# Second chunk of the first FFN's down products in seven products in place of eight, with its hidden tiles fetched in pairs

## The chip, the cores and the metric

One Trainium2 chip; the program runs on 8 cores, each with one eighth of the 1024 tokens as its own. The time is that of the slowest core in microseconds of the device.

## What is computed

A block of a language model and a pooling block behind it, in f32. The change lies in the first feed-forward network (FFN), whose reference is, cut to what matters:

```python
D_MODEL = 1024; SEQ = 1024; D_FF = 2816
def swiglu(h, w_gate, w_up, w_down):
    return (jax.nn.silu(h @ w_gate) * (h @ w_up)) @ w_down
...
x = x + 0.5 * swiglu(rmsnorm(x, ffn1_norm[l]), ffn1_w_gate[l], ffn1_w_up[l], ffn1_w_down[l])
```

Every core computes this first FFN for all 1024 tokens (its result feeds retention and attention over the whole sequence); from the mixing on, each core mostly treats its own 128 tokens and 16 before them.

## The kernel before

**Layout.** Features lie on the 128 partitions, tokens along the free axis. The hidden size 2816 is 22 tiles of 128 (`FT`), the model size 8 tiles (`KT`). A product that must be exact to f32 is three products of parts (`three`, L589 to L593): the high part of the weights by the high and by the low part of the operand, and the low part of the weights by the high part. The high part is a copy by ScalarE (`hi`, L1090 for weights; `split_hi`, L1148 for hidden tiles), the low part the difference, by VectorE (`lo`, L1492; `split_lo`, L1601).

**Up products.** For each hidden tile from the third on, gate and up make one block product of 2 x 2 by 2 x 2 blocks in seven products in place of eight (`product`, `PRODUCTS`; sums of blocks of weights by VectorE L1538, of tokens once at the start). Parts of the sums are kept by ScalarE (`keep`, L1129) and joined by VectorE (L1580). The hidden tile goes to DRAM (`store_hidden`, L505), since the on-chip memory can't hold all.

**Down products.** `CHUNKS = ((0, 4), (4, 6), (10, 6), (16, 6))`: the 22 hidden tiles are summed in four chunks of 4, 6, 6 and 6. In a chunk, TensorE goes over the 8 output tiles m (a group each), the chunk's hidden tiles and the two halves of 512 tokens; VectorE then adds half of the group to the residual `xt` (evacuation, L1722) and signals `group_read`. A group's two PSUM banks of 8 come free for the group four later. Hidden tiles come back from DRAM (`load_hidden`, L518) into the tiles T1 and T2 by turns, and are split under the chunk before. For the second chunk that is done under the first: at step m of the first chunk ScalarE does `hi` of the weights three units on, then `split_hi`; VectorE does `lo`, `split_lo`, evacuation m. Weights have 4 slots for their parts (`W`) and 3 for what is loaded (`R1`), so a unit's parts are made three units ahead.

**Queues.** The order on each engine is the program's, written out by hand; each engine waits on semaphores in that order. SyncE (SP) issues all the DMAs named here. Behind the last up product it loads the residual in 8 tiles (L522), stores the last hidden tile (L505, after `hidden_done` of all 22) and, since T1 and T2 must be free, waits for that store to land before it loads tile 4 into T1. Tiles `acc` and `rstd` are scratch of the up products (the up value, and the factor of the norm), out of use from the last hidden tile on.

## Time and profile before

| | us |
|---|---|
| median of 2 runs | 1192.03 (1191.54 to 1192.53) |
| the profiled execution, its own time | 1192.03 |
| its span, slowest core | 1190.2 |
| spans of the 8 cores | 1184.5 to 1190.2 |
| first chunk, on that core | 437.51 to 481.03 |
| second chunk | 481.03 to 546.3 |

The span runs from the first to the last instruction of a core; the execution's own time holds the start and the end around it as well. Lines as L518 are those of the kernel before. PE is TensorE, DVE VectorE, ACT ScalarE, POOL GpSimd, SP SyncE. In a row of a timeline stand the start and the duration in us, engine, line, operation, what it writes and reads with shapes, and in brackets the idle time ahead of it and who ended it. In a row of windows stand the length, then for each engine the busy time and the instructions, then the granted clock of TensorE as a share of 2.4 GHz, the share of the DMA engines and GB/s.

### The profile page before, as it was taken

The numbers are of one execution on the slowest core, as the hardware profiler recorded it, in microseconds if no ns is written. First come the engines' busy times: TensorE is split into PE (matmuls) and PEld (weight loads), VectorE is DVE, ScalarE is ACT, GpSimd is POOL, SyncE is SP. The second block draws the span as 40 slices with busy tenths as digits, with TensorE's granted clock in tenths as the row PEclk, the third lists the DMA queues.
The fourth block names the chain that finished last, engine by engine and source line by source line (L and its number), as shares of the span: only waits on it lengthen the run. The fifth ranks groups of instructions, "written<-read, shape, count | busy, mean of one in ns | idle before, by whom it ended". The sixth has DMA issues, their size and how long they took to land.

```text
span 1190.2 us, 15733 instructions; the slowest of 8 cores (1184.5 to 1190.2 us)
## 1 busy us (share of the span) xinstructions
PE 1177.5 (99%) x6480; PEld 1023.5 (86%) x6480; DVE 632.7 (53%) x862; ACT 390.6 (33%) x616; POOL 89.8 (8%) x83
## 2 busy tenths in 40 slices
PE   8999999999999999999999999999999999999997
PEld 7878888888888888888888888978888999999997
DVE  4997666666666655533335564255389332221063
ACT  4953333433333332222113410233065433000123
POOL 0000000000000000000002331030100431000100
PEclk9999999999999999999999999999999999999999
DMA  8533132231313185422312231254025875878872
GB/s 252 188 106 106 53 107 66 94 96 64 107 53 124 53 258 164 157 89 93 107 40 66 66 130 41 94 179 114 21 83 164 260 256 165 272 265 259 274 240 75
DMA packets 48368, 160.75 MB, mean 135 GB/s; under 512 B 5784, under 2 KB 7192, under 8 KB 48168
## 3 DMA queue, kind: packets, MB, share of 16 engines
q1 hardware_dynamic: 45360, 153.06, 39.8%
q10 hardware_dynamic: 2936, 6.67, 2.1%
q8 instruction: 52, 0.85, 0.3%
q14 instruction: 20, 0.16, 0.0%
HBM read 144.06 MB, written 12.06 MB: 131 GB/s over the span
## 4 chain that ended last, share of the span: by engine, by line
PE 91%; DVE 4%; DMA 2%; issue 1%; SPq 1%; ACT 1%; POOL 0%; DVEq 0%; POOLq 0%; ACTq 0%
PE ps L591 19%; PE ps L593 19%; PE ps L592 19%; PE ps L676 18%; PE ps L685 2%; PE ps L687 2%; PE ps L686 2%; PE ps L936 1%; DMA opf<-in_x 1%; PE ps L885 1%; PE ps L819 1%; DMA raw<-in_w_dk 1%; PE ps L693 1%; PE ps L694 1%; PE ps L695 1%
## 5 line engine op out<-in xcount | busy, mean ns | idle before, releaser
L591 PE MATMUL ps<-op,wa 128*128 128x512 f32 x592 | 230.6, 390 | 2.1 <-DVE wa L1535 1.5
L592 PE MATMUL ps<-op,wa 128*128 128x512 f32 x592 | 230.3, 389 | 0.0
L593 PE MATMUL ps<-op,wa 128*128 128x512 f32 x592 | 230.3, 389 | 0.0
L591 PEld LDWEIGHTS ps<-op,wa 128*128 128x128 f32 x592 | 111.1, 188 | 26.6 <-DVE wa L1535 2.0
L593 PEld LDWEIGHTS ps<-op,wa 128*128 128x128 f32 x592 | 111.1, 188 | 23.3
L592 PEld LDWEIGHTS ps<-op,wa 128*128 128x128 f32 x592 | 111.1, 188 | 22.9
L1090 ACT ACTIVATE w_hi<-raw 128x768 fp32r<-128x768 f32 (+2 forms) x55 | 48.8, 897 | 158.4 <-PE ps L593 104.1
L1722 DVE SCALAR_TENSOR_TENSOR xt<-ps,xt 128x1024 f32<-128x1024 f32 x32 | 39.1, 1222 | 91.6 <-PE ps L593 91.6
L1129 ACT ACTIVATE kept<-ps 128x512 f32<-128x512 f32 x80 | 47.6, 596 | 95.5 <-PE ps L593 95.5
L1492 DVE TENSOR_TENSOR w_lo<-raw,w_hi 128x768 fp32r<-128x768 f32 (+2 forms) x54 | 63.4, 1178 | 24.8 <-ACT w_hi L1090 24.7
L591 PE MATMUL ps<-hd,w_hi 128*128 128x512 f32 x192 | 74.7, 389 | 0.0
L592 PE MATMUL ps<-hd,w_hi 128*128 128x512 f32 x192 | 74.7, 389 | 0.0
L593 PE MATMUL ps<-hd,w_lo 128*128 128x512 f32 x192 | 74.7, 389 | 0.0
L1556 DVE TENSOR_TENSOR wa<-waf,wa 128x2048 fp32r<-128x2048 f32 x20 | 45.8, 2292 | 48.9 <-ACT wa L1107 48.8
L591 PE MATMUL ps<-hd_even,w_hi 128*128 128x512 f32 x160 | 62.2, 389 | 0.0
L592 PE MATMUL ps<-hd_even,w_hi 128*128 128x512 f32 x160 | 62.2, 389 | 0.0
L593 PE MATMUL ps<-hd_even,w_lo 128*128 128x512 f32 x160 | 62.2, 389 | 0.0
L1134 ACT ACTIVATE gate_hidden<-gate_hidden 128x512 f32<-128x512 f32 x40 | 25.3, 632 | 89.9 <-DVE gate_hidden L1585 89.9
L685 PE MATMUL ps<-w_hi,r 128*128 128x512 f32 (+1 forms) x144 | 52.9, 367 | 0.0
L686 PE MATMUL ps<-w_lo,r 128*128 128x512 f32 (+1 forms) x144 | 52.6, 366 | 0.0
L687 PE MATMUL ps<-w_hi,r 128*128 128x512 f32 (+1 forms) x144 | 52.6, 365 | 0.0
L2064 POOL COPY xq<-xt 128x144 f32<-128x144 f32 x8 | 2.4, 304 | 649.4 <-DVE xt L1722 649.4
(318 smaller groups left out, 2223.4 us busy)
## 6 DMA issues: line engine op xcount, KB each, us to landing
hidden_spill<-T SPq DMA_DIRECT2D x22, 512.0 KB, 8.5
raw_up<-in_w_gate SPq DMA_DIRECT2D x20, 512.0 KB, 6.6
raw_up<-in_w_up SPq DMA_DIRECT2D x20, 512.0 KB, 7.6
raw<-in_w_down SPq DMA_DIRECT2D x26, 384.0 KB, 3.8
T<-hidden_spill SPq DMA_DIRECT2D x18, 512.0 KB, 4.8
raw_more<-in_w_up SPq DMA_DIRECT2D x10, 512.0 KB, 4.8
raw_late<-in_w_gate SPq DMA_DIRECT2D x9, 512.0 KB, 4.7
raw_late<-in_w_up SPq DMA_DIRECT2D x9, 512.0 KB, 4.8
```

The lines of the kernel that those rows point to most:

```text
L591: pe.matmul(dst, w[0], x_hi, start=first, stop=False, skip_group_check=True)
L592: pe.matmul(dst, w[0], x_lo, start=False, stop=False, skip_group_check=True)
L593: return pe.matmul(dst, w[1], x_hi, start=False, stop=last, skip_group_check=True)
L676: mm = pe.matmul(bank(n)[:, 0:cols.stop - cols.start], raw_of(u)[:, w0 + i], x[:, k, cols], start=start and i == 0, stop=stop and i == len ...
L685: pe.matmul(cols, hi, w_hi[:, slots, k], start=k == 0, stop=False, skip_group_check=True)
L686: pe.matmul(cols, hi, w_lo[:, slots, k], start=False, stop=False, skip_group_check=True)
L687: return pe.matmul(cols, lo, w_hi[:, slots, k], start=False, stop=k == KT - 1, skip_group_check=True)
L1090: act.activation(w_hi[:, i % W, 0:k], raw_of(u)[:, 0:k], ACT.Copy).then_inc(sem["weights_hi"], 1)
L1129: act.activation(kept[:, i], ps[:, 4 * (f % 2) + (0, 2, 0, 0)[i]], ACT.Copy).then_inc(sem["product_kept"], 1)
L1492: dve.tensor_tensor(w_lo[:, i % W, 0:k], raw_of(u)[:, 0:k], w_hi[:, i % W, 0:k].bitcast(F32), ALU.subtract).then_inc(sem["weights_lo"], 1)
L1556: dve.tensor_tensor(flat[1], src, flat[0].bitcast(F32), ALU.subtract).then_inc(sem["up_lo"], 1)
L1722: dve.scalar_tensor_tensor(out=xt[:, m], in0=slot(n), scalar=0.5, in1=xt[:, m], op0=ALU.mult, op1=ALU.add).then_inc(sem["group_read"], 1)
```

## The change

The second chunk (`SC = 1`, hidden tiles 4 to 9) is computed as four block products, one for each pair of output tiles p and p + 4 (`PAIRS`): 2 x 2 blocks of weights (output tile of the pair by half of the chunk, `SK` = 3 hidden tiles) by 2 x 2 blocks of hidden values (half of the chunk by half of the tokens), in the same seven products as the up part, each over 3 tiles. For that

- the six hidden tiles are loaded as three pairs (4 + i, 7 + i) (`load_hidden_pair`): pair 0 into `acc` and `rstd`, issued ahead of the last store; pair 1 into T1 and T2, when the last store has landed; pair 2 into `acc` and `rstd` again, when the high and low parts of pair 0 are done;
- VectorE makes four sums of halves for each pair (`hidden_token_sums`), ScalarE and VectorE the parts of the two blocks and of the four sums (`hidden_blocks_hi`, `hidden_sums_hi` and `_lo`), pair i in steps 2i and 2i + 1 of the first chunk; the first pair of output tiles needs all three pairs;
- of each pair's weights four sums are made (`weight_sums`), for the first pair in step 5 of the first chunk;
- ScalarE keeps four partial results a pair (`keep_down`), VectorE adds eight halves into `xt` (`add_pair`);
- the hidden tiles of the third chunk are split inside the four pairs, those of the fourth in the third chunk as before; two tiles of the third chunk lie elsewhere (`hd_fifth`, `hd_sixth`).

```diff
 PRODUCTS = ((A11, B11, 0, True), (S1A, T1B, 2, True), (S2A, T2B, 0, False), (S4A, B22, 2, False), (A12, B21, 1, True), (S3A, T3B, 0, False),
             (A22, T4B, 3, True))
 NP = len(PRODUCTS)
+
+SC, PAIRS, SK = 1, 4, 3
...
+        def hidden_stage(i):
+
+            if i == 1:
+                return (T1, rest_in[0], 48), (T2, rest_in[1], 48)
+            return (acc, tile_in[1], 80 + 8 * i), (rstd, tile_in[2], 64 + 8 * i)
...
+            def load_hidden_pair(i):
+                if i == 0:
+                    sp.wait_ge(sem["hidden_done"], FT)
+                elif i == 1:
+                    for f in range(2):
+                        sp.wait_ge(hidden_stored[f], 16 * FT // 2)
+                else:
+                    sp.wait_ge(sem["hidden_lo"], CHUNKS[SC][0] + 2)
+                    sp.wait_ge(sem["block_lo"], 2 * KT + 2)
+                for f, (dst, done, _) in zip((CHUNKS[SC][0] + i, CHUNKS[SC][0] + SK + i), hidden_stage(i)):
+                    sp.wait_ge(hidden_stored[f % 2], 16 * (f // 2 + 1))
+                    sp.dma_start(dst[:], spill[f]).then_inc(done, 16)
...
+            load_hidden_pair(0)
             store_hidden(FT - 1)
-            for u in (*range(6, U["rq"]), *range(U["rv"], U["rv"] + 2), *range(U["rq"], U["rv"]), *range(U["rv"] + 2, len(UNITS))):
-                c, m = (u - 6) // KT + 1, (u - 6) % KT
-                if c < len(CHUNKS) and m < CHUNKS[c][1]:
-                    load_hidden(CHUNKS[c][0] + m)
+            load_hidden_pair(1)
+            load(6)
+            load(7)
+            load_hidden_pair(2)
+            pairs_at, third = U["f1_down1"], U["f1_down2"]
+            load(pairs_at + 1)
+            load(pairs_at + 3)
+            for p in range(1, PAIRS):
+                load(pairs_at + 4 * p + 1)
+                load(pairs_at + 4 * p + 3)
+                load_hidden(CHUNKS[2][0] + 2 * p - 2)
+                load_hidden(CHUNKS[2][0] + 2 * p - 1)
...
+            def down_pair(p):
+
+                u, n, here_ = U["f1_down1"] + 4 * p, N["f1_down1"] + 2 * p, 4 * (FT - 2 + p)
+                pe.wait_ge(sem["group_read"], n - 2)
+                if p == 0:
+                    pe.wait_ge(sem["block_lo"], 2 * KT + 2 * SK)
+                    pe.wait_ge(sem["hidden_lo"], CHUNKS[SC][0] + 2 * SK)
+                for i, (weight, operand, bank_, first) in enumerate(PRODUCTS):
+                    if i in (0, 1, 6):
+                        wait_split(pe, u + (1, 2, 0, 0, 0, 0, 3)[i])
+                    if i in (2, 3, 5):
+                        pe.wait_ge(sem["product_kept"], here_ + (0, 0, 1, 2, 0, 3)[i])
+                    e, at_k = ENTRY[weight]
+                    s = place[u + e] % W
+                    for k in range(SK):
+                        mm = three(ps[:, 4 * (p % 2) + bank_], (w_hi[:, s, at_k + k], w_lo[:, s, at_k + k]), hidden_op[operand][:, 0, k],
+                                   hidden_op[operand][:, 1, k], first and k == 0, k == SK - 1)
+                    mm.then_inc(sem["product_done"], 1)
...
+            def hidden_blocks_hi(i):
+
+                (a_, a_in, a_count), (b_, b_in, b_count) = hidden_stage(i)
+                act.wait_ge(sem["product_done"], NP * FT)
+                act.wait_ge(sem["hidden_done"], FT)
+                act.wait_ge(a_in, a_count)
+                act.activation(hidden_first[:, 0, i], a_[:, 0:512], ACT.Copy).then_inc(sem["block_hi"], 1)
+                act.wait_ge(b_in, b_count)
+                act.activation(hidden_blocks[:, :, 0, i], b_[:].rearrange("p (h n) -> p h n", h=2), ACT.Copy).then_inc(sem["block_hi"], 1)
+
+            def hidden_sums_hi(i):
+
+                act.wait_ge(sem["token_sums"], 4 * KH + 4 * (i + 1))
+                act.activation(hidden_sums[:, :, 0, i], hidden_raw[:, :, 1, i], ACT.Copy).then_inc(sem["hidden_hi"], 2)
+
+            def keep_down(p, i):
+
+                act.wait_ge(sem["product_done"], NP * (FT + p) + (1, 2, 3, 6)[i])
+                if p:
+                    act.wait_ge(sem["joined"], 4 * (FT - 2) + 7 * (p - 1) + (1, 2, 3, 7)[i])
+                act.activation(kept_down[:, i], ps[:, 4 * (p % 2) + (0, 2, 0, 0)[i]], ACT.Copy).then_inc(sem["product_kept"], 1)
...
+                    if c == 0 and m < 2 * SK:
+                        (hidden_sums_hi if m % 2 else hidden_blocks_hi)(m // 2)
                     hi(u)
...
+            def hidden_token_sums(i):
+
+                (a_, a_in, a_count), (b_, b_in, b_count) = hidden_stage(i)
+                t1_, t2_, t3_, t4_ = (hidden_raw[:, j, 1, i] for j in range(4))
+                (a_l, a_r), (b_l, b_r) = ((x[:, 0:512], x[:, 512:]) for x in (a_, b_))
+                dve.wait_ge(sem["product_done"], NP * FT)
+                dve.wait_ge(a_in, a_count)
+                dve.wait_ge(b_in, b_count)
+                dve.tensor_tensor(t3_, b_r, a_r, ALU.subtract).then_inc(sem["token_sums"], 1)
+                dve.tensor_tensor(t1_, a_r, a_l, ALU.subtract).then_inc(sem["token_sums"], 1)
+                dve.wait_ge(sem["token_sums"], 4 * KH + 4 * i + 1)
+                dve.tensor_tensor(t2_, a_l, t3_, ALU.add).then_inc(sem["token_sums"], 1)
+                dve.wait_ge(sem["token_sums"], 4 * KH + 4 * i + 3)
+                dve.tensor_tensor(t4_, b_l, t2_, ALU.subtract).then_inc(sem["token_sums"], 1)
+
+            def hidden_blocks_lo(i):
+
+                (a_, _, _), (b_, _, _) = hidden_stage(i)
+                dve.wait_ge(sem["block_hi"], 2 * KT + 2 * i + 1)
+                dve.tensor_tensor(hidden_first[:, 1, i], a_[:, 0:512], hidden_first[:, 0, i].bitcast(F32), ALU.subtract).then_inc(sem["block_lo"], 1)
+                dve.wait_ge(sem["block_hi"], 2 * KT + 2 * i + 2)
+                dve.tensor_tensor(hidden_blocks[:, :, 1, i], b_[:].rearrange("p (h n) -> p h n", h=2), hidden_blocks[:, :, 0, i].bitcast(F32),
+                                  ALU.subtract).then_inc(sem["block_lo"], 1)
+
+            def hidden_sums_lo(i):
+
+                dve.wait_ge(sem["hidden_hi"], CHUNKS[SC][0] + 2 * (i + 1))
+                dve.wait_ge(sem["token_sums"], 4 * KH + 4 * (i + 1))
+                dve.tensor_tensor(hidden_sums[:, :, 1, i], hidden_raw[:, :, 1, i], hidden_sums[:, :, 0, i].bitcast(F32),
+                                  ALU.subtract).then_inc(sem["hidden_lo"], 2)
+
+            def weight_sums(p):
+
+                first, second = U["f1_down1"] + 4 * p + 1, U["f1_down1"] + 4 * p + 3
+                s2, s4, s1, s3 = (down_sums[:, j] for j in range(4))
...
+                dve.wait_ge(raw_in[raw_slot(second)], 16 * raw_rank[second])
+                dve.tensor_tensor(s1, raw_of(second)[:, 0:SK], raw_of(second)[:, SK:2 * SK], ALU.add).then_inc(sem["up_sums"], 1)
+                dve.wait_ge(raw_in[raw_slot(first)], 16 * raw_rank[first])
+                dve.tensor_tensor(s3, raw_of(first)[:, 0:SK], raw_of(second)[:, 0:SK], ALU.subtract).then_inc(sem["up_sums"], 1)
+                dve.wait_ge(sem["up_sums"], at_ + 1)
+                dve.tensor_tensor(s2, s1, raw_of(first)[:, 0:SK], ALU.subtract).then_inc(sem["up_sums"], 1)
+                dve.wait_ge(sem["up_sums"], at_ + 3)
+                dve.tensor_tensor(s4, raw_of(first)[:, SK:2 * SK], s2, ALU.subtract).then_inc(sem["up_sums"], 1)
...
+                if c == SC:
+                    dve.wait_ge(sem["group_read"], KT)
+                    for p in range(PAIRS):
+                        u = U["f1_down1"] + 4 * p
+                        lo(u)
+                        add_pair(p, 0)
+                        add_pair(p, 1)
+                        if p + 1 < PAIRS:
+                            weight_sums(p + 1)
+                        if p != 2:
+                            split_lo(CHUNKS[2][0] + min(2 * p, 4))
+                        add_pair(p, 2)
+                        lo(u + 1)
+                        add_pair(p, 3)
+                        add_pair(p, 4)
+                        lo(u + 2)
+                        if p != 2:
+                            split_lo(CHUNKS[2][0] + min(2 * p, 4) + 1)
+                        add_pair(p, 5)
+                        add_pair(p, 6)
+                        lo(u + 3)
+                        add_pair(p, 7)
+                    dve.wait_ge(sem["joined"], 4 * (FT - 2) + 7 * PAIRS)
+                    continue
...
-                    lo(u)
-                    if c + 1 < len(CHUNKS) and m < CHUNKS[c + 1][1]:
-                        split_lo(CHUNKS[c + 1][0] + m)
+                    if m != 5:
+                        lo(u)
+                    if c == 0 and m < 2 * SK:
+                        if m % 2 == 0:
+                            hidden_token_sums(m // 2)
+                        else:
+                            hidden_blocks_lo(m // 2)
+                            hidden_sums_lo(m // 2)
+                        if m == 5:
+                            weight_sums(0)
+                    if m == 5:
+                        lo(u)
+                    if c == 2 and m < CHUNKS[3][1]:
+                        split_lo(CHUNKS[3][0] + m)
```

VectorE, first chunk, steps 0 to 2, in the kernel before (hd are the parts of the second chunk's hidden tiles, T_55 and T_56 are T1 and T2, xt with group_done the evacuations):

```order
L1492 TENSOR_TENSOR w_lo<-raw,w_hi 128x512 [waits weights_hi]
L1601 TENSOR_TENSOR hd<-T_55,hd 128x1024 [waits hidden_hi]
L1722 SCALAR_TENSOR_TENSOR xt<-ps,xt 128x1024 [waits x_in0,group_done]
L1492 TENSOR_TENSOR w_lo<-raw,w_hi 128x512 [waits weights_hi]
L1601 TENSOR_TENSOR hd<-T_56,hd 128x1024 [waits hidden_hi]
L1722 SCALAR_TENSOR_TENSOR xt<-ps,xt 128x1024 [waits x_in1,group_done]
L1492 TENSOR_TENSOR w_lo<-raw,w_hi 128x512 [waits weights_hi]
L1601 TENSOR_TENSOR hd<-T_55,hd 128x1024 [waits hidden_hi]
L1722 SCALAR_TENSOR_TENSOR xt<-ps,xt 128x1024 [waits x_in2,group_done]
```

The same steps in the changed kernel (hidden_raw are the sums, hidden_first and hidden_blocks the parts of the blocks, hidden_sums those of the sums):

```order
L1643 TENSOR_TENSOR w_lo<-raw,w_hi 128x512 [waits weights_hi]
L1762 TENSOR_TENSOR hidden_raw<-rstd,acc 128x512 [waits tile_in2,tile_in1,product_done]
L1763 TENSOR_TENSOR hidden_raw<-acc 128x512
L1765 TENSOR_TENSOR hidden_raw<-acc,hidden_raw 128x512 [waits token_sums]
L1767 TENSOR_TENSOR hidden_raw<-rstd,hidden_raw 128x512 [waits token_sums]
L1981 SCALAR_TENSOR_TENSOR xt<-ps,xt 128x1024 [waits x_in0,group_done]
L1643 TENSOR_TENSOR w_lo<-raw,w_hi 128x512 [waits weights_hi]
L1773 TENSOR_TENSOR hidden_first<-acc,hidden_first 128x512 [waits block_hi]
L1775 TENSOR_TENSOR hidden_blocks<-rstd,hidden_blocks 128x2x512 [waits block_hi]
L1782 TENSOR_TENSOR hidden_sums<-hidden_raw,hidden_sums 128x4x512 [waits token_sums,hidden_hi]
L1981 SCALAR_TENSOR_TENSOR xt<-ps,xt 128x1024 [waits x_in1,group_done]
L1643 TENSOR_TENSOR w_lo<-raw,w_hi 128x512 [waits weights_hi]
```

Between two evacuations there stood one hidden tile's low part; there now stand four sums, or three low parts of 512, 1024 and 2048 elements, and evacuation 0 is behind the first sums.

VectorE, steps 4 and 5 of the first chunk, in the changed kernel (down_sums are the weight sums; the low part `w_lo<-raw,w_hi 128x768` at the end is that of the first weights the second chunk uses):

```order
L1767 TENSOR_TENSOR hidden_raw<-rstd,hidden_raw 128x512 [waits token_sums]
L1981 SCALAR_TENSOR_TENSOR xt<-ps,xt 128x1024 [waits x_in4,group_done]
L1773 TENSOR_TENSOR hidden_first<-acc,hidden_first 128x512 [waits block_hi]
L1775 TENSOR_TENSOR hidden_blocks<-rstd,hidden_blocks 128x2x512 [waits block_hi]
L1782 TENSOR_TENSOR hidden_sums<-hidden_raw,hidden_sums 128x4x512 [waits token_sums,hidden_hi]
L1796 TENSOR_TENSOR down_sums<-raw 128x384 [waits raw_in0,hidden_lo,block_lo]
L1798 TENSOR_TENSOR down_sums<-raw 128x384 [waits raw_in2]
L1800 TENSOR_TENSOR down_sums<-down_sums,raw 128x384 [waits up_sums]
L1802 TENSOR_TENSOR down_sums<-raw,down_sums 128x384 [waits up_sums]
L1643 TENSOR_TENSOR w_lo<-down_sums,w_hi 128x768 [waits weights_hi]
L1981 SCALAR_TENSOR_TENSOR xt<-ps,xt 128x1024 [waits x_in5,group_done]
L1643 TENSOR_TENSOR w_lo<-raw,w_hi 128x768 [waits weights_hi]
```

In the kernel before, one low part of weights and one of a hidden tile stood between evacuations 4 and 5; there now stand eight operations, and the low part of the first weights (the last row) follows evacuation 5.

ScalarE, first chunk, steps 0 to 2 in the kernel before:

```order
L1090 ACTIVATE w_hi<-raw 128x512 [waits raw_in0,hidden_lo]
L1148 ACTIVATE hd<-T_55 128x1024 [waits product_done,rest_in0]
L1090 ACTIVATE w_hi<-raw 128x512 [waits group_done,raw_in1]
L1148 ACTIVATE hd<-T_56 128x1024 [waits product_done,rest_in1]
L1090 ACTIVATE w_hi<-raw 128x512 [waits group_done,raw_in2]
L1148 ACTIVATE hd<-T_55 128x1024 [waits product_done,rest_in0]
```

and in the changed kernel:

```order
L1267 ACTIVATE hidden_first<-acc 128x512 [waits hidden_done,tile_in1,product_done,hidden_lo]
L1269 ACTIVATE hidden_blocks<-rstd 128x2x512 [waits tile_in2]
L1198 ACTIVATE w_hi<-raw 128x512 [waits raw_in0]
L1274 ACTIVATE hidden_sums<-hidden_raw 128x4x512 [waits token_sums]
L1198 ACTIVATE w_hi<-raw 128x512 [waits group_done,raw_in1]
L1267 ACTIVATE hidden_first<-T_55 128x512 [waits rest_in0,hidden_done,product_done]
L1269 ACTIVATE hidden_blocks<-T_56 128x2x512 [waits rest_in1]
L1198 ACTIVATE w_hi<-raw 128x512 [waits group_done,raw_in2]
L1274 ACTIVATE hidden_sums<-hidden_raw 128x4x512 [waits token_sums]
```

The high part of the weights (L1090 before, L1198 now) stood ahead of the hidden tile in each step, and now stands behind it. TensorE's first product of the second chunk reads `hidden_first` and waits for hidden_lo, weights_lo, block_lo and group_read together.

SyncE, around the last store, before:

```order
L522 DMA xt<-in_x 128x1024 [waits product_done] x3
L505 DMA hidden_spill<-T_56 128x1024 [waits hidden_done]
L518 DMA T_55<-hidden_spill 128x1024 [waits hidden_stored1,hidden_stored0]
L482 DMA raw<-in_w_down 128x512 [waits weights_lo]
L518 DMA T_56<-hidden_spill 128x1024 [waits hidden_stored1,hidden_stored0]
L482 DMA raw<-in_w_down 128x512 [waits weights_lo]
```

and now:

```order
L591 DMA xt<-in_x 128x1024 [waits product_done] x3
L587 DMA acc<-hidden_spill 128x1024 [waits hidden_stored0,hidden_done]
L587 DMA rstd<-hidden_spill 128x1024 [waits hidden_stored1]
L560 DMA hidden_spill<-T_56 128x1024 [waits hidden_done]
L587 DMA T_55<-hidden_spill 128x1024 [waits hidden_stored1,hidden_stored0]
L587 DMA T_56<-hidden_spill 128x1024 [waits hidden_stored0]
L537 DMA raw<-in_w_down 128x512 [waits weights_lo] x2
L587 DMA acc<-hidden_spill 128x1024 [waits hidden_stored0,block_lo,hidden_lo]
L587 DMA rstd<-hidden_spill 128x1024 [waits hidden_stored1]
```

The two loads into `acc` and `rstd` stand between the residual's last loads and the store.

## Rows read from the trace of the kernel before

**Rows 1.** Page, head and part 1.
```profile
span 1190.2 us, 15733 instructions; the slowest of 8 cores (1184.5 to 1190.2 us)
...
PE 1177.5 (99%) x6480; PEld 1023.5 (86%) x6480; DVE 632.7 (53%) x862; ACT 390.6 (33%) x616; POOL 89.8 (8%) x83
```

**Rows 2.** Windows over the first and the second chunk: length, busy us (instructions), clock, DMA.
```profile
437.50:481.00 43.50, 43.50 (x193) 36.04 (x192) 20.65 (x21) 10.64 (x13) 0.00 (x0) 1.00 0.61 198
481.00:546.30 65.30, 65.30 (x289) 54.05 (x288) 26.99 (x26) 12.70 (x14) 0.00 (x0) 1.00 0.36 117
```

**Rows 3.** Timeline of TensorE, the first product of either chunk: start, us.
```profile
437.51 0.39 PE L591 MATMUL ps<-hd_even,w_hi 128*128 128x512 f32 x1
...
481.03 0.39 PE L591 MATMUL ps<-hd,w_hi 128*128 128x512 f32 x1
```

**Rows 4.** SyncE's DMA issues around the last store; then landing times, L522's last two and L505's.
```profile
434.41 2.09 SPq L522 DMA_DIRECT2D xt<-in_x  x3
441.00 0.33 SPq L505 DMA_DIRECT2D hidden_spill<-T  x1
449.68 0.33 SPq L518 DMA_DIRECT2D T<-hidden_spill  x1
...
DMA to landing us min/median/max: 12.0/12.2/12.5
...
DMA to landing us min/median/max: 8.6/8.6/8.6
```

**Rows 5.** Timeline of VectorE in the first chunk, around its longest idle time.
```profile
440.89 0.68 DVE L1492 TENSOR_TENSOR w_lo<-raw,w_hi 128x512 fp32r<-128x512 f32 x1
454.85 1.22 DVE L1601 TENSOR_TENSOR hd<-T,hd 128x1024 fp32r<-128x1024 f32 x1 [13.28 <-ACT hd L1148]
```

**Rows 6.** Groups by line and form, 200 to 560 us: count, busy us, mean ns, idle before.
```profile
L1556 DVE TENSOR_TENSOR wa<-waf,wa 128x2048 fp32r<-128x2048 f32 x12 | 27.5, 2293 | 33.7 <-ACT wa L1107 33.7
L1107 ACT ACTIVATE wa<-waf 128x1024 fp32r<-128x1024 f32 x22 | 23.2, 1053 | 0.0
L1722 DVE SCALAR_TENSOR_TENSOR xt<-ps,xt 128x1024 f32<-128x1024 f32 x17 | 20.7, 1220 | 38.6 <-PE ps L593 38.6
...
L1538 DVE TENSOR_TENSOR waf<-raw_up 128x512 f32<-128x512 f32 x22 | 14.1, 684 | 0.0
...
L1492 DVE TENSOR_TENSOR w_lo<-raw,w_hi 128x768 fp32r<-128x768 f32 x13 | 12.3, 948 | 0.0
...
L1090 ACT ACTIVATE w_hi<-raw 128x768 fp32r<-128x768 f32 x13 | 10.8, 841 | 50.1 <-PE ps L593 50.1
...
L1492 DVE TENSOR_TENSOR w_lo<-raw,w_hi 128x512 fp32r<-128x512 f32 x8 | 5.3, 684 | 0.3 <-ACT w_hi L1090 0.3
...
L1090 ACT ACTIVATE w_hi<-raw 128x512 fp32r<-128x512 f32 x8 | 4.7, 619 | 0.0
```

**Rows 7.** Timeline of VectorE in the up products: start to start of its operations.
```profile
383.77 1.28 DVE L1538 TENSOR_TENSOR waf<-raw_up 128x512 f32<-128x512 f32 x2
384.97 0.69 DVE L1538 TENSOR_TENSOR waf<-waf,raw_up 128x512 f32<-128x512 f32 x1
385.69 0.69 DVE L1538 TENSOR_TENSOR waf<-raw_up,waf 128x512 f32<-128x512 f32 x1
...
390.32 2.29 DVE L1556 TENSOR_TENSOR wa<-waf,wa 128x2048 fp32r<-128x2048 f32 x1 [2.81 <-ACT wa L1107]
392.53 0.69 DVE L1556 TENSOR_TENSOR wa<-raw_up,wa 128x512 fp32r<-128x512 f32 x1
```

**Rows 8.** Timeline of TensorE behind its longest gap.
```profile
780.04 0.47 PE L591 MATMUL ps<-r,w_hi 128*128 128x512 f32 x1 [1.88 <-DVE w_lo L1492]
...
783.97 0.42 PE L592 MATMUL ps<-r,w_hi 128*128 128x512 f32 x1
```

**Rows 9.** Page, part 6: DMA issues, count, KB each, median us to landing.
```profile
T<-hidden_spill SPq DMA_DIRECT2D x18, 512.0 KB, 4.8
```

143 lines of the change are left out of this document (120 added, 23 removed).

## Prediction

> **What bounds the kernel now.** I read the page first. TensorE is busy for 1177.5 of 1190.2 us [rows 1], so a saving counts only where TensorE does less, and a delay only where TensorE stands still. The profiled execution took 1192.03 us, 1.8 above its span; 1192.03 is also the median of the runs shown, so the sum is made on either without a correction. Then the windows over the two chunks: in both TensorE is busy for the whole window at a granted clock of 1.00 [rows 2]. Its timeline gives the price of a product: the first chunk has 8 x 4 x 2 x 3 = 192 products, and its first starts at 437.51, that of the second chunk at 481.03 [rows 3], so one costs 43.52 / 192 = 0.2267 us start to start. (The 0.39 us of a row is a pipelined duration, not its price.) Last, what VectorE and ScalarE do under the first chunk, because the change puts the preparation of the seven products there. VectorE works for only 20.65 of 43.5 us [rows 2], but its idle time is one hole, 13.28 us before 454.85 [rows 5], in which the hidden tiles are still on their way from DRAM. That hole is what the change must be read against: free time before the data is there is of no use to it.
>
> **Removed.** The second chunk had 8 x 6 x 2 x 3 = 288 products of 512 columns; it now has 4 pairs x 7 products x 3 tiles x 3 = 252. 36 x 0.2267 = 8.2 us less, all on the engine that sets the end. The Trainium skill ("TensorE: Matmul & The Clock Gate", section "Back-to-back issue gap") gives 215.7 ns for such a spacing when isolated and about 131 ns sustained. By the first figure the saving would be an estimated 7.8 us, by the second 4.7; the 192 starts of this trace bear out neither exactly, lie near the first, and the measurement decides.
>
> **When the hidden tiles come.** The first pair of tiles (4 and 7) is now issued where the last store stood, 441.00 in the trace, and the store behind it [rows 4]. The queue is not empty there: the last two residual loads (issued at 435.1 and 435.9, inside the row of three from 434.41) need 12.0 and 12.5 us, so the last lands at 448.4, and the store issued at 441.00 lands 8.6 us later, at 449.6. Each piece of 512 KB comes 1.2 to 1.3 us behind the one before it. The first tile takes the store's place, 449.6, and the second lands at 450.9. I take 450.9; the bounds are 445.8 (4.8 us from issue, the median of a load on a quiet queue [rows 9]) and 453.9 (12.5 us, what the longest-waiting residual needed, from an issue at 441.4).
>
> **What VectorE has to do after that.** Start to start, by [rows 6, 7]: 0.60 us for 512 elements a partition (383.77 to 384.97 is two of them), 0.72 if it waits for the operation just before, 2.21 for 2048 (390.32 to 392.53). For 1024 I take 1.14 (1.22 less the 0.08 by which neighbours overlap), for 768 0.87, for 384, which no row shows, 0.47 on the same line (bounds 0.34, half of a 512 row, and 0.68, all of it). Per pair of tiles: four token sums 2.5, low parts 0.60 + 1.14 + 2.21 = 3.95. ScalarE: 0.61 for 512, 0.84 for 768, 1.05 for 1024, so 2.0 for 2048. A hand-over costs 0.1.
>
> The walk, in the order that both engines now have. ScalarE's high parts of the first weights used to stand ahead of the hidden tiles, and now stand behind them: it copies tile 7 from 451.0, unit 3 at 452.0, and VectorE's low part of unit 3 runs 452.65 to 453.3. TensorE needs it at 437.51 + 72 x 0.2267 = 453.8; just in time. Token sums to 455.85, evacuation of group 0 to 457.0. Now VectorE waits for the first time: ScalarE copies the 2048 sums (455.95 to 457.95) and only then unit 4 (to 458.45), so the low part of unit 4 is ready at 459.2, when TensorE wants it (459.3). Low parts of pair 0 and evacuation 1: 464.3. Unit 5: 464.9 (wanted 464.7). Token sums of the second pair, whose landing is no issue (store landed at 452.2 and about 5 us [rows 9], long before 464.9): 467.4. Evacuation 2: 468.6. The same wait for ScalarE again, 1.6 us, unit 6 at 470.8 (wanted 470.4). Low parts and evacuation 3: 475.9. Unit 7: 476.5. So TensorE ends the first chunk at 482.05 instead of 481.03, 1.0 late. VectorE still has to do, ahead of what the first product of the new chunk waits for: token sums (to 479.0), evacuation 4 (480.2), low parts of pair 2 (484.1), four weight sums (486.15), ScalarE's copy of them (487.1), the low part of that (488.15), evacuation 5 (489.3), and the low part of the first weights (490.2). Evacuation 5 is waited for too, since the first pair takes the banks of groups 4 and 5. TensorE starts the second chunk at 490.3 instead of 481.03: 9.2 us late, 8.2 of them in one gap. Bounds: with the landing at 445.8 and no waits for ScalarE, 9.2 - 5.1 - 3 = about 1; with 453.9, 12.2.
>
> **The clock after the gap.** TensorE has one longer gap in this trace, 1.88 us, and the products behind it run at half clock: ten starts from 780.04 to 783.97 take 3.93 us where 10 x 0.2267 = 2.27 would be due [rows 8], that is 1.2 GHz instead of 2.4 for about 1.7 us of loss. A gap four times as long should do no less. I take 1.7; bounds 0 (no fall) and 3.4 (twice the row). The Trainium skill (same page, "Why this matters for your kernels") warns against idle gaps of some microseconds between bursts of matmuls because the clock then drops back; by that rule the fall is certain here, by the row it is likely, and the price is the row's.
>
> **Inside the four pairs.** One pair is 63 x 0.2267 = 14.3 us of TensorE. VectorE has four low parts (3 x 0.87 + 0.47 = 3.1), eight half adds of 512 (4.8), four weight sums (2.0) and two splits (2.3): 12.2 us. ScalarE, at the prices above, 3 x 0.84 + 0.5 + 4 x 0.61 + 2 x 1.05 = 7.6. Both fit. The tightest place is the third weights: its slot is free after product 6 (12.24 + 0.2 into the pair), ScalarE finishes the kept part and the copy at 13.85, VectorE gets to it behind the last adds at 14.65 and ends at 15.6; TensorE wants it at 14.28 + 2.04 = 16.3. 0.7 us to spare, so 0; bounds 0 and 3.2 (each of some 15 operations 0.1 dearer: 1.5 - 0.7 = 0.8 a pair). What is stored and loaded otherwise has the same bytes and is asked for later than before; third and fourth chunk keep their order; 0.
>
> **Sum.** -8.2 + 9.2 + 1.7 = +2.7. 1192.0 + 2.7 = 1194.7 us.
>
> **Rivals.** (a) The saving arrives whole: 1192.0 - 8.2 = 1183.9. For it speaks that VectorE is at half load under the first chunk; against it, that half is the hole of 13.28 us before the data. It needs the preparation to end 9 us sooner than the rows give. 5%. (b) The preparation is late by less: the first pair lands some 3 to 4 us sooner (its issue stands beside a queue whose loads take 4.8 us when it is quiet), or ScalarE's waits shrink. Late by 4 to 6, the clock falls or not: -8.2 + 5 + 0 to 1.7, about 1189.7. 22%. (c) The other side, slower yet: the pair loop is bound by VectorE. Its place is the third weights of each pair, its price what 15 operations are dearer than 0.05 each (the 0.7 of slack over 15); at 0.1, 4 x 0.8 = 3.2 on top of the sum, 1197.9. For it speaks that 12.2 of 14.3 us leaves little for hand-overs; against it, that the up products have the same pattern of kept parts, sums and low parts, and TensorE is busy for 99% of the span [rows 1]. 13%. (d) The clock falls for longer than the row shows, or loads land late in most cores: +1.7 to +3 on the sum, about 1197. 10%.
>
> **How the numbers follow.** Forecast 50%: 1194.7, with 1192 to 1196.5 as its own range. The range for 8 in 10 takes in most of (b), (c) and (d): 1187.5 to 1198.0; left out are (a) and the ends. A measurement of this kernel tells about 2%, 24 us, from no change. Every case here lies within that: faster 0.01, same 0.98, slower 0.01.
>
> **What would show it.** In the profile of the changed kernel: 252 products in the second chunk; TensorE's first gap of several microseconds right behind the first chunk, ended by VectorE's low part of weights, of about 8 us; some ten products at half clock behind it; VectorE without a break of over 2 us between 453 and 490; no gap of TensorE between the pairs; the first chunk 43.5 to 44.5 us long, the second, from its first product, 57.1 + 1.7. The forecast is wrong if the gap is under 5 us, if the first pair of tiles lands before 448, or if gaps stand inside the pairs.

## The result, and the profile after

The changed kernel takes 1196.65 us (median of 41 executions, 1194.27 to 1372.33), the kernel before 1192.21 (40 executions). The ratio is 1.0057, with a 95% interval of 1.0035 to 1.0078: slower by 4.2 to 9.3 us, 6.8 in the middle, where +2.7 (1.0023) was forecast. Of the executions under 1200 us (26 of the changed kernel, 28 of the kernel before) the medians are 1195.5 and 1191.6, +3.9; the others have a lower mean granted clock on some cores (in the profiled one for 160 us at 0.81), which is a subject of the experiments.

The page after, head and part 1, against [rows 1]: TensorE has 36 products fewer and 5.1 us less busy time, VectorE 36 us more.

```profile
span 1192.9 us, 15797 instructions; the slowest of 8 cores (1188.3 to 1211.6 us)
## 1 busy us (share of the span) xinstructions
PE 1172.4 (98%) x6444; PEld 1017.6 (85%) x6444; DVE 669.0 (56%) x925; ACT 409.1 (34%) x643; POOL 89.9 (8%) x83
```

Cores 6 and 7 of this execution are at 0.81 from 789 to 949 us, so all rows below are core 2's (span 1192.9). SyncE's issues, which answer to [rows 4], and ScalarE's first copies from the landed tiles:

```profile
441.11 0.33 SPq L587 DMA_DIRECT2D acc<-hidden_spill  x1
441.49 0.63 SPq L587 DMA_DIRECT2D rstd<-hidden_spill  x1
442.16 0.72 SPq L560 DMA_DIRECT2D hidden_spill<-T  x1
```

```profile
449.90 0.63 ACT L1267 ACTIVATE hidden_first<-acc 128x512 fp32r<-128x512 f32 x1 [13.88 <-DMA acc<-hidden_spill]
451.12 1.06 ACT L1269 ACTIVATE hidden_blocks<-rstd 128x1024 fp32r<-128x1024 f32 x1 [0.59 <-DMA rstd<-hidden_spill]
```

Tile 7 is copied from 451.12; the walk had 451.0. VectorE, from its hole of 11.65 us (13.28 in [rows 5]) to the last thing TensorE waits for:

```profile
452.74 0.69 DVE L1643 TENSOR_TENSOR w_lo<-raw,w_hi 128x512 fp32r<-128x512 f32 x1 [11.65 <-ACT w_hi L1198]
...
458.52 0.69 DVE L1643 TENSOR_TENSOR w_lo<-raw,w_hi 128x512 fp32r<-128x512 f32 x1 [1.43 <-ACT w_hi L1198]
...
469.98 0.69 DVE L1643 TENSOR_TENSOR w_lo<-raw,w_hi 128x512 fp32r<-128x512 f32 x1 [1.43 <-ACT w_hi L1198]
...
485.57 0.56 DVE L1802 TENSOR_TENSOR down_sums<-raw,down_sums 128x384 f32<-128x384 f32 x1
487.03 0.96 DVE L1643 TENSOR_TENSOR w_lo<-down_sums,w_hi 128x768 fp32r<-128x768 f32 x1 [0.91 <-ACT w_hi L1198]
487.91 1.22 DVE L1981 SCALAR_TENSOR_TENSOR xt<-ps,xt 128x1024 f32<-128x1024 f32 x1
489.04 0.95 DVE L1643 TENSOR_TENSOR w_lo<-raw,w_hi 128x768 fp32r<-128x768 f32 x1
```

After the data came it stands still only three times. Twice, for 1.43 us, it waits for a ScalarE copy of weights that is behind the copy of the sums, four times as large; the third time, for 0.91 us, for ScalarE's copy of the weight sums that it has just made itself. TensorE, whose first product of the second chunk stood at 481.03 [rows 3], starts it at 490.14 and is at half clock behind the gap, as in [rows 8]:

```profile
490.14 0.77 PE L673 MATMUL ps<-hidden_first,w_hi 128*128 128x512 f32 x1 [7.92 <-DVE w_lo L1643]
490.70 0.63 PE L674 MATMUL ps<-hidden_first,w_hi 128*128 128x512 f32 x1
491.13 0.63 PE L675 MATMUL ps<-hidden_first,w_lo 128*128 128x512 f32 x1
...
495.33 0.40 PE L673 MATMUL ps<-hidden_sums,w_hi 128*128 128x512 f32 x1
495.56 0.39 PE L674 MATMUL ps<-hidden_sums,w_hi 128*128 128x512 f32 x1
```

A product costs 0.43 from start to start there, 0.23 behind it. Windows of the first chunk, the gap and the rest of the second chunk, against [rows 2]: the granted clock is 0.54 around the gap and 1.00 again after it, and TensorE has no further idle time, so none between the pairs.

```profile
434.60:486.50 51.90, 47.52 (x207) 38.02 (x205) 34.22 (x40) 14.76 (x18) 0.00 (x0) 0.99 0.52 174
486.50:496.00 9.50, 5.86 (x15) 4.68 (x16) 7.34 (x8) 2.98 (x5) 0.00 (x0) 0.54 0.43 134
496.00:547.00 51.00, 51.00 (x225) 42.03 (x224) 39.41 (x58) 24.62 (x34) 0.00 (x0) 1.00 0.32 100
```

One thing there was in no step of the prediction. The price of a product depends on which tile it reads:

```profile
506.44 0.39 PE L674 MATMUL ps<-hidden_sums,w_hi 128*128 128x512 f32 x1
506.67 0.39 PE L675 MATMUL ps<-hidden_sums,w_lo 128*128 128x512 f32 x1
506.90 0.39 PE L673 MATMUL ps<-hidden_first,w_hi 128*128 128x512 f32 x1
507.13 0.39 PE L674 MATMUL ps<-hidden_first,w_hi 128*128 128x512 f32 x1
...
508.53 0.39 PE L674 MATMUL ps<-hidden_first,w_hi 128*128 128x512 f32 x1
508.76 0.39 PE L675 MATMUL ps<-hidden_first,w_lo 128*128 128x512 f32 x1
509.00 0.39 PE L673 MATMUL ps<-hidden_sums,w_hi 128*128 128x512 f32 x1
```

The nine products of `hidden_first` take 509.00 - 506.90 = 2.10, 0.2333 each, and those of `hidden_sums` ahead of them 0.2267. `hidden_first` and `hd_fifth` (third chunk) lie over `xq`. In the third chunk the 48 products of `hd_fifth` cost 0.2333 each, the 48 of `hd_sixth`, which come right behind them, 0.2300, and all others 0.2267.

From the starts of the four chunks on each core (before: 43.52, 65.28, 65.28 and 65.28 us on all eight, 239.4 in all), over the eight cores of the profiled execution:

| stage | before | after, mean (spread) | difference | forecast |
|---|---|---|---|---|
| first chunk to the second's start | 43.52 | 53.13 (51.96 to 54.10) | +9.6 | +9.2 |
| second chunk, products | 65.28 | 57.5 | -7.8 | -8.2 |
| second chunk, half clock | 0 | 1.9 (1.3 to 2.5) | +1.9 | +1.7 |
| third chunk | 65.28 | 65.76 | +0.5 | 0 |
| fourth chunk | 65.28 | 65.28 | 0 | 0 |
| sum | 239.4 | 243.6 (242.2 to 244.8) | +4.2 | +2.7 |

The 57.5 is what the second chunk takes in a run below that has no half clock. On four of the eight cores TensorE already waits 0.4 to 1.1 us in the first chunk, for the low part of unit 3; on core 2 it doesn't.

### The profile page after: what moved, and what is told of

Read it like the earlier page. It is cut to its first block, busy times and chain, and to the rows that moved or that the text cites. A ratio compares the mean times of both kernels' runs of the same rounds, so it can differ in the third digit from the quotient of the medians.

```text
span 1211.6 us, 15797 instructions; the slowest of 8 cores (1188.3 to 1211.6 us)
## 1 busy us (share of the span) xinstructions
PE 1192.5 (98%) x6444; PEld 1035.8 (85%) x6444; DVE 669.5 (55%) x925; ACT 410.4 (34%) x643; POOL 89.1 (7%) x83
## 4 chain that ended last, share of the span: by engine, by line
PE 58%; DMA 1%; DVE 1%; ACT 0%; issue 0%; POOL 0%; DVEq 0%; SPq 0%; ACTq 0%; POOLq 0%
PE ps L777 18%; PE ps L673 8%; PE ps L674 8%; PE ps L675 8%; PE ps L787 3%; PE ps L788 3%; PE ps L786 3%; PE ps L1041 1%; PE ps L990 1%; PE ps L963 1%; PE ps L964 1%; DMA raw<-in_w_dk 1%; PE ps L924 1%; PE ps L794 1%; PE ps L795 1%; PE ps L796 1%
## 5 line engine op out<-in xcount | busy, mean ns | idle before, releaser
L1198 ACT ACTIVATE w_hi<-raw 128x1024 fp32r<-128x1024 f32 (+3 forms) x55 | 47.7, 874 | 124.4 <-PE ps L675 59.7
L1643 DVE TENSOR_TENSOR w_lo<-raw,w_hi 128x1024 fp32r<-128x1024 f32 (+3 forms) x54 | 61.7, 1147 | 41.8 <-ACT w_hi L1198 41.7
L1237 ACT ACTIVATE kept<-ps 128x512 f32<-128x512 f32 x80 | 47.7, 597 | 97.1 <-PE ps L675 97.0
L1981 DVE SCALAR_TENSOR_TENSOR xt<-ps,xt 128x1024 f32<-128x1024 f32 x24 | 29.3, 1222 | 52.0 <-PE ps L675 52.0
L786 PE MATMUL ps<-w_hi,r 128*128 128x512 f32 (+1 forms) x144 | 55.7, 387 | 0.0
L788 PE MATMUL ps<-w_hi,r 128*128 128x512 f32 (+1 forms) x144 | 55.4, 385 | 0.0
L787 PE MATMUL ps<-w_lo,r 128*128 128x512 f32 (+1 forms) x144 | 55.4, 385 | 0.0
L673 PE MATMUL ps<-hd_even,w_hi 128*128 128x512 f32 x128 | 50.3, 393 | 1.2 <-DVE w_lo L1643 1.1
L675 PE MATMUL ps<-hd_even,w_lo 128*128 128x512 f32 x128 | 49.8, 389 | 0.0
L674 PE MATMUL ps<-hd_even,w_hi 128*128 128x512 f32 x128 | 49.8, 389 | 0.0
L1215 ACT ACTIVATE wa<-raw_up 128x1024 fp32r<-128x1024 f32 (+1 forms) x40 | 33.6, 840 | 36.0 <-PE ps L675 36.0
L1215 ACT ACTIVATE wa<-waf 128x1024 fp32r<-128x1024 f32 x40 | 42.0, 1053 | 3.2 <-DVE waf L1689 3.2
L673 PE MATMUL ps<-r,w_hi 128*128 128x512 f32 x96 | 39.9, 416 | 1.8 <-DVE w_lo L1643 1.8
```

The costliest lines, as they stand in the source:

```text
L673: pe.matmul(dst, w[0], x_hi, start=first, stop=False, skip_group_check=True)
L674: pe.matmul(dst, w[0], x_lo, start=False, stop=False, skip_group_check=True)
L675: return pe.matmul(dst, w[1], x_hi, start=False, stop=last, skip_group_check=True)
L786: pe.matmul(cols, hi, w_hi[:, slots, k], start=k == 0, stop=False, skip_group_check=True)
L787: pe.matmul(cols, hi, w_lo[:, slots, k], start=False, stop=False, skip_group_check=True)
L788: return pe.matmul(cols, lo, w_hi[:, slots, k], start=False, stop=k == KT - 1, skip_group_check=True)
```

## The experiments

All edits are made to the changed kernel, unless said otherwise. The theory going in: the preparation by VectorE and ScalarE behind the landing of the first pair sets the start of the second chunk; the gap costs a second time by the clock; the operand's place costs 0.9. The first four kernels ran on a chip where, in every execution, the granted clock of every core fell to 0.81 again and again (its mean over a span was 0.83 to 0.94, and the kernel before took 1291.85 us). The times there say little about the change. Three of the kernels ran once more on the same chip, when the clock no longer did that.

**1. The first pair issued behind the last store.**

```diff
-            load_hidden_pair(0)
             store_hidden(FT - 1)
+            load_hidden_pair(0)
```

> One half of the change undone: the loads of the first pair of hidden tiles stand behind the last store again, still into acc and rstd. Theory (the chain on VectorE and ScalarE that begins with the second tile's landing sets the start of the second chunk): the second tile lands one piece, 1.2 to 1.3 us, later, the second chunk starts 1.2 us later, that is 53.9 us behind the start of the first chunk where the changed kernel's cores have 52.0 to 54.1 (median 52.7), and the time is 1.2 us longer. Rival (the store's landing, or the second pair behind it, sets the start): the store lands 2.5 us sooner and the second chunk starts sooner, time 1 to 2 us shorter.

1290.41 us beside 1291.85. Again on the same chip, when the kernel before took 1192.17:

> The kernel with the first pair's loads behind the last store, once more, on a chip whose clock is hopefully not held down (in the first four runs all cores ran at 0.90 to 0.93). Theory: the second tile lands 1.2 us later and so does the start of the second chunk, 53.9 us behind that of the first against 52.7; time 1.2 us over the changed kernel, about 1.0043 of the kernel before. Rival: the start is set by the store or the second pair, and comes 1 to 2 us sooner.

1217.4 us, ratio 1.0192 (1.0121 to 1.0263). The second chunk starts 52.9 to 55.9 us after the first, on average 54.8; the changed kernel has 53.1 in the result and 53.5 in point 6, so it is 1.2 to 1.6 later, where the theory has 1.2. ScalarE copies tile 7 later by the same 1.2 to 1.6 (15.8 us behind the first chunk's start instead of 14.1 and 14.5). The other 20 us were in neither expectation: all 8 executions have a stretch at 0.81 on two to six cores, in the profiled one from 499 to 662 us.

**2. The gap filled with products of no use**, which reach the output nowhere.

```diff
+                if p == 0:
+                    pe.wait_ge(sem["group_read"], 5)
+                    for _ in range(34):
+                        pe.matmul(ps[:, 0], hd_even[:, 0, 0, 0:P], hd_even[:, 1, 0, 0:512], start=True, stop=True, skip_group_check=True)
                 pe.wait_ge(sem["group_read"], n - 2)
```

> 34 more products of 512 columns (34 x 0.2267 = 7.7 us), whose result is not used, stand on TensorE ahead of the waits of the first pair of output tiles, so that TensorE has work in its gap. Theory (the gap of 7.9 us costs twice: once itself, once in half clock behind it): the start of the second chunk doesn't move, the second chunk takes 57.2 us instead of 58.8 to 60.1, the time is 2.3 us shorter than that of the changed kernel. Rival (the products of the second chunk are slow for another reason, their operands or the waits inside the pairs): the second chunk stays at 59 to 60 us and the time is the same.

1293.02 beside 1291.85. Again:

> The kernel with 34 more products in TensorE's gap, once more. Theory (the gap costs a second time, in half clock behind it): start of the second chunk as in the changed kernel (52.0 to 54.1 us behind that of the first), the second chunk 57.2 us instead of 58.8 to 60.1, time 2.3 us below the changed kernel's, about 1.0013 of the kernel before. Rival (other reasons): second chunk 59 to 60 us, ratio about 1.003.

1194.41 us, ratio 1.0008 (0.9976 to 1.0039); starts as late as in the changed kernel (51.9 to 54.8), and the second chunk is 57.51 to 57.54 us on every core. So the gap itself costs by the clock as well. Of the 0.4 between 57.5 and 57.1, the rows give 36 x 0.0067 = 0.24 to the products that read `hidden_first` and some 0.1 to products of `hidden_sums` right behind them; `hidden_first` itself was never moved, so its place is argued from the rows here and tested only for `hd_fifth`, in point 6.

**3. ScalarE's copy of the weights ahead of its copy of the hidden parts**, in steps 0 to 4.

```diff
+                    if m != 5:
+                        hi(u)
                     if c == 0 and m < 2 * SK:
                         (hidden_sums_hi if m % 2 else hidden_blocks_hi)(m // 2)
-                    hi(u)
+                    if m == 5:
+                        hi(u)
```

> ScalarE's order alone: in steps 0 to 4 of the first chunk the high part of the weights stands ahead of the hidden tiles' parts again. Theory: VectorE's low part of unit 3 is done at 441 as before, its token sums begin at 451.2 instead of 453.35 (2.1 us), and its two waits of 1.4 us for units 4 and 6 go; the second chunk starts 4.9 us sooner, the gap is 3 to 4 us instead of 7.9, the time 4.9 us shorter, about 1190.5, or more if the clock then falls for less. Rival (VectorE is bound by landings, not by ScalarE's order): the waits turn into waits for DMA and the start moves by less than 1 us.

1283.37 (before 1291.85); second start 46.6 to 47.7 after the first. Again:

> The kernel in which ScalarE makes the weights' high parts ahead of the hidden tiles' in steps 0 to 4, once more. Theory: second chunk starts 4.9 us sooner than in the changed kernel, 47.3 to 48 us behind the first; gap of about 4 us; if the clock falls as before, time 4.9 us below the changed kernel's, ratio 0.999; if it doesn't, 0.997. Rival (ScalarE's order is covered by landings): start moves by less than 1 us, ratio 1.003.

1211.41 us, ratio 1.0144 (1.0054 to 1.0234). Second start 46.9 to 50.1 (mean 48.4), 4.8 sooner, half of the lateness. As expected before the run, 2 x 1.43 of it are VectorE's two waits for weights behind the copy of the sums, and some 2.1 the low part of unit 3, which no longer has to wait for the tiles. Cores without a stretch at 0.81 have spans of 1183 to 1189; all 6 executions have the stretch on others, in the profiled one from 495 to 655 us.

The traces of these runs and of those of point 6 show how the start is made up. From ScalarE's copy of tile 7 to TensorE's first product of the second chunk pass 39.0 us on average over the cores in the changed kernel, in the result and in point 6 alike, and the same 39.0 with the pair behind the store and with the gap filled, wherever the landing lies; with the weights first it is 33.9. The landing and the walk behind it are thus two terms that add up.

**4. The same, with the 12 token sums made by GpSimd**, and VectorE's evacuations ahead of its low parts of the sums. One of the twelve, cut:

```diff
-                dve.tensor_tensor(t3_, b_r, a_r, ALU.subtract).then_inc(sem["token_sums"], 1)
...
+                pool.tensor_tensor(t3_, b_r, a_r, ALU.subtract).then_inc(sem["token_sums"], 1)
```

> As the run with the weights first, and the twelve token sums are made by GpSimd, idle there, instead of VectorE; VectorE evacuates ahead of the low parts of the sums. Theory (VectorE's work behind the landing is the bound): 7.6 us of work leave VectorE; GpSimd needs about 1.25 us each (2.5 for 1024 elements), 5 us a pair, last pair loaded about 465, sums at 471, high parts 473, low parts 475, weight sums 477, weights ready at 480: TensorE's gap ends or is under 1 us, the clock does not fall, the saving of 8.2 us arrives: 1184 us. Rival (GpSimd is slower beside a busy VectorE, or slows it): a gap of 3 to 8 us stays, 1188 to 1195 us.

1283.66, as much as without it (1283.37), second start 47.2 to 49.2. It ran only on the slow clock, at which the first chunk alone keeps TensorE for 46.6 us or more, so neither the 1184 us of the theory nor the gap of 3 to 8 us of the rival could come out. But on the three cores where TensorE waits for the weights (1.2 to 2.0 us) it starts at 48.3 to 49.2, no sooner than with the sums on VectorE (48.4), where the theory had the weights ready before the first chunk ends. The rival's mechanism is there in the timelines of GpSimd and of VectorE on core 0:

```profile
480.98 3.33 POOL L2322 TENSOR_TENSOR hidden_raw<-T 128x512 f32<-128x512 f32 x1
484.27 1.74 POOL L2324 TENSOR_TENSOR hidden_raw<-T,hidden_raw 128x512 f32<-128x512 f32 x1
```

```profile
475.21 1.77 DVE L1761 TENSOR_TENSOR hidden_first<-acc,hidden_first 128x512 fp32r<-128x512 f32 x1
476.90 2.31 DVE L1763 TENSOR_TENSOR hidden_blocks<-rstd,hidden_blocks 128x1024 fp32r<-128x1024 f32 x1
...
484.78 1.21 DVE L1964 SCALAR_TENSOR_TENSOR xt<-ps,xt 128x1024 f32<-128x1024 f32 x1
...
495.50 0.68 DVE L1761 TENSOR_TENSOR hidden_first<-acc,hidden_first 128x512 fp32r<-128x512 f32 x1
```

Over the eight cores the low part of `hidden_first` takes VectorE 1.77 us in 16 cases and 0.68 in 8; with the sums on VectorE (point 3) it takes 0.68 or 0.69 in all 24. GpSimd needs 1.3 to 3.4 us for a sum. The evacuation, which reads PSUM, stays at 1.2, also while GpSimd is at work (484.78). By the Trainium skill ("GPSIMD Engine Reference", section "1. Specifications") the two contend when a VectorE operation has two inputs in SBUF, and these rows agree.

**5. The whole walk reordered**: the third kernel, and VectorE makes the weight sums ahead of the last low part of sums and the low parts of the first weights ahead of evacuations 5 and 6; TensorE's first product waits only for what it reads, the second for the rest.

```diff
-                pe.wait_ge(sem["group_read"], n - 2)
                 if p == 0:
+                    pe.wait_ge(sem["group_read"], 5)
                     pe.wait_ge(sem["block_lo"], 2 * KT + 2 * SK)
-                    pe.wait_ge(sem["hidden_lo"], CHUNKS[SC][0] + 2 * SK)
+                else:
+                    pe.wait_ge(sem["group_read"], n - 2)
...
+                    if p == 0 and i == 1:
+                        pe.wait_ge(sem["group_read"], 6)
+                        pe.wait_ge(sem["hidden_lo"], CHUNKS[SC][0] + 2 * SK)
...
+                            if m == 5:
+                                weight_sums(0)
                             hidden_sums_lo(m // 2)
...
+                    if c == 0 and m == 5:
                         lo(u)
+                        lo(u + 1)
+                    if c == 0 and m == 6:
+                        lo(u + 1)
```

> As the run with the weights first, and: VectorE makes the four weight sums ahead of the low parts of the last sums (ScalarE's copy of them is then hidden), the low parts of the first three weight units ahead of evacuation 5, 6 and 7; TensorE's first product waits for evacuation 4 and the blocks' parts alone, the second for evacuation 5 and the sums. Theory (VectorE's chain sets the start): 0.9 + 1.1 us less ahead of the first product than with the weights first, start 45.3 us behind that of the first chunk (43.5 would be no gap), gap 1 to 2 us, the clock does not fall, second chunk 57.2 us: 8.2 - 1.8 - 0.5 = 5.9 us saved of the kernel before, ratio 0.995. Rival (something else, such as TensorE's waits in the pairs, takes what is gained): second chunk 59 us or more, ratio 0.998 or above.

1203.13 us in the median, ratio 0.9965 (0.9907 to 1.0022), so no difference is shown by the times together. Second start 44.2 to 46.1 (mean 45.6), a gap of 1.6 to 2.4 us on seven cores and 0.6 on the eighth. The clock, which was expected to hold, falls on four cores (second chunk 59.1) and holds on four (57.5). 5 of 12 executions are without a stretch at 0.81, at 1185.2 to 1189.5; the kernel before without one has 1190.2 to 1192.6.

**6. The changed kernel, `hd_fifth` elsewhere, the residual behind the pair, and all together**, on one chip (before 1190.97). First the changed kernel as it is:

> The changed kernel once more, beside the next three on the same chip. Theory: start of the second chunk 52.0 to 54.1 us behind that of the first, second chunk 58.8 to 60.1, third 65.76, time 1194.3 to 1197.2 us where no die is held down.

1216.65 us, ratio 1.0212 (1.0199 to 1.0226). All 8 executions have the stretch. In the profiled one cores 0 to 3 are free of it and have spans of 1190.7 to 1192.4; core 4 has it from 498.8 to 659.6 us. Windows of core 4 ahead of it, over most of it and behind it:

```profile
480.00:490.00 10.00, 2.07 (x10) 0.85 0.00 1
494.00:655.00 161.00, 161.00 (x617) 0.82 0.27 84
656.00:700.00 44.00, 44.00 (x194) 0.98 0.14 48
```

617 products in 161 us, where 0.2267 us each would give 710. Then the fifth tile of the third chunk off `xq`:

```diff
-        hd_fifth = over("hd_fifth", [P, 2, S], F32R, a_xq)
+        hd_fifth = over("hd_fifth", [P, 2, S], F32R, a_t + 8 * K1)
```

> The changed kernel with hd_fifth laid over acc and rstd in place of xq, nothing else. In the changed kernel the products that read hd_fifth (48 in the third chunk) and hidden_first (36 in the second), both in that upper region, start 0.2334 us apart, all others 0.2267. Theory (the place of the operand costs it): the third chunk takes 65.28 + 0.1 instead of 65.76 us, the time is 0.3 to 0.5 us shorter, not measurable as a time. Rival (the shape of the tile, or what runs beside it): the third chunk stays at 65.76.

1217.18 us, ratio 1.0221 (1.0207 to 1.0235); on the four cores without the stretch the third chunk is 65.28 us again instead of 65.76. The place of the operand is shown as the cause of that 0.5, 0.3 of it on the products that read the tile and 0.2 on those right behind them. The last three residual loads behind the pair and the store:

```diff
-                load_residual(2 * u - 5)
-                load_residual(2 * u - 4)
-            load_residual(KT - 1)
+                if u < 5:
+                    load_residual(2 * u - 5)
+                    load_residual(2 * u - 4)
             load_hidden_pair(0)
             store_hidden(FT - 1)
+            for m in range(5, KT):
+                load_residual(m)
```

> The changed kernel with the last three residual loads (tiles 5 to 7, 1.5 MB) issued behind the first pair of hidden tiles and the last store. Theory (the chain on VectorE and ScalarE begins with the second tile's landing and sets the start of the second chunk): the pair lands 3 x 1.2 = 3.6 us sooner, TensorE starts the second chunk 3.6 us sooner, 48.4 to 50.5 us behind the first, the gap is 4.5 instead of 7.9 us; time 3.6 us below the changed kernel's, more if the clock falls for less. Rival (the end of the chain is bound by what comes later: residual tiles, second and third pair, weights): the start moves by less than 1 us, or evacuations wait for the residual.

1212.91 us, ratio 1.0187 (1.0173 to 1.0201). Second start 49.1 to 51.8 (mean 49.9), 3.6 sooner than the 53.5 of the changed kernel on this chip, as expected. The landing behind the residual loads is thus a cause of its own. And the reordered walk with both:

> The reordered kernel with both of these: hd_fifth elsewhere and the residual's last three loads behind the first pair. Theory: the reordered kernel started its second chunk 44.2 to 46.1 us behind the first, 0.7 to 2.5 late; with the landing 3.6 us sooner it is not late at all: 43.5 us, no gap, no fall of the clock, second chunk 57.5, third 65.4: 8.2 - 0.4 - 0.1 = 7.6 us below the kernel before, 1184 to 1184.5 us, ratio 0.9936. Rival (a landing or the pairs' own waits bind next): start 1 us or more late, ratio 0.995 or above.

1184.47 us, ratio 0.9943 (0.9930 to 0.9957), 6.8 us faster than the kernel before (5 executions), and so faster than both. Three cores start the second chunk at 43.52, as before the change, the slowest at 45.05; the second chunk is 57.5, the third 65.28. Spans and clock:

```profile
core 0: 1179.3 us, clock 0.999
...
core 3: 1181.6 us, clock 0.999
```

By then one thing stood open. Without a stretch at 0.81 anywhere were: on these two chips, of the kernels with a gap of 3 us or more 0 of 33 executions; with a gap of 2 us, 5 of 12; and of those with none (before, the filled gap, all together) 35 of 51. That is a correlation over kernels that differ in more than the gap.

**7. A gap in the kernel before**, which has none of the change in it. VectorE makes five sums that nobody reads, and TensorE waits for them ahead of the second chunk.

```diff
+                    if c == 1 and m == 0:
+                        pe.wait_ge(sem["gap_made"], 5)
...
+                        dve.wait_ge(sem["group_read"], KT)
+                        for i in range(5):
...
+                            dve.tensor_tensor(rstd[:], acc[:], acc[:], ALU.add).then_inc(sem["gap_made"], 1)
```

> The kernel before, with nothing of the change in it: between the last product of the first chunk and the first of the second TensorE waits for five sums of 1024 elements that VectorE makes in a tile nobody reads, on all cores; the output stays right. Gap by the rows: 1.2 for VectorE's last addition and 5 x 1.3, about 8 us. Theory (an idle TensorE of about 8 us on all cores in the middle of the down products is what brings the stretch of 160 us at a granted clock of 0.81): start of the second chunk 51.5 after the first, half clock for 7 to 10 us behind it (+2), and on nearly all executions a stretch at 0.81 on some cores, so ratio 1.02 to 1.028 (+8 +2 +16 to +23). Rival (the stretch belongs to the changed kernel's seven products, or to the chip): only the gap and the half clock, +10 us, ratio 1.008 to 1.009.

> The same kernel with the same wait, and 36 products of no use (128x512, from tiles that are ready) ahead of it, so that TensorE is busy in it. Theory: the same late start, no half clock, the second chunk at 65.3, and the stretch at 0.81 no oftener than in the kernel before: ratio 1.006 to 1.008. If the ratio is near 1.02 as well, the idle time isn't the cause of the stretch.

> The same as the first, with two sums in place of five: gap about 4 us. The kernel with the reordered walk had a gap of 2 us and seven of twelve executions with a stretch. Theory: start 4 us late, half clock of 3.4 us on some or all cores (+0 to +1), and the stretch in some executions and not in others; the ratio 1.004 without and 1.015 to 1.02 with it. Rival: no half clock and no stretch below some length of gap, ratio 1.003 to 1.004.

> The changed kernel with 34 products of no use in the gap, on the chip of the other three. Theory: as on chip 11, every start as in the changed kernel (late by 9 to 10), the second chunk 57.5, no half clock, ratio 1.000 to 1.003, where the changed kernel itself has 1.0212 on chip 15. Rival (the stretch comes with the seven products): ratio 1.015 to 1.02.

This was a third chip, on which the kernel before (1235.39, 1217.15 to 1320.91) has in every execution a lower mean clock on all cores (0.86 to 0.975), and the profiles of all four kernels show stretches at 0.81 late in the program, behind 768 us. So the times are compared among each other, and the profiles stage by stage. The medians over that of the kernel before are 1.026 with the gap, 1.006 with it filled, 1.014 with the short gap and 1.002 for the changed kernel with its gap filled. With the gap 1267.48 us (8 executions, none under 1266.3); with the same gap filled 1242.96 (9 executions, 7 of them 1242.1 to 1247.3, two at 1226.6 and 1226.8). The two differ in 36 products that do nothing, and the kernel without them is 24.5 us slower. Windows of core 3, of the kernel with the gap and then of the one with it filled, ahead of the gap and behind it:

```profile
474.00:479.00 5.00, 5.00 (x24) 1.00 0.42 100
496.00:656.00 160.00, 160.00 (x611) 0.81 0.23 73
```

```profile
474.00:479.00 5.00, 5.00 (x24) 1.00 0.43 138
496.00:656.00 160.00, 160.00 (x707) 1.00 0.26 82
```

Core 2 of the kernel with the gap, in steps of 2 us, shows the order of things: TensorE stops at 481.5, the clock falls to 0.50 at 486 to 487, TensorE starts again at 490, the clock is back by 494, and from 496 it is 0.81.

```profile
484.00:486.00 2.00, 0.00 (x0) 1.00 0.85 270
486.00:488.00 2.00, 0.00 (x0) 0.61 0.43 172
488.00:490.00 2.00, 0.00 (x0) 0.50 0.00 0
490.00:492.00 2.00, 1.86 (x5) 0.50 0.10 16
492.00:494.00 2.00, 2.00 (x8) 0.68 0.86 295
494.00:496.00 2.00, 2.00 (x10) 0.97 0.38 156
496.00:498.00 2.00, 2.00 (x9) 0.81 0.00 0
```

In the profiled execution four cores go this way; the other four have the half clock and no stretch behind it. With the filled gap the second chunk, from its first product that counts, is 65.28 to 65.45 us on all eight. The short gap (second start 47.7 to 50.0) gives 1252.62 in the median, but four of its eight executions are at 1242.0 to 1243.9; in the profiled one every core has the half clock (second chunk 67.0 to 68.1) and none a stretch behind it. The changed kernel with its gap filled takes 1237.46, 2 us over the kernel before, with the second chunk at 57.5 on all cores. So 4 us of an idle TensorE bring the half clock on every core, and 8 us bring, on this chip, the stretch as well on some of them; the kernel with the gap has none of the seven products, so they aren't needed for it. Whether the four slower executions with the short gap (1261.4 us and more) have it is not known, since 3 of 11 of the kernel before take 1257 us and more too. That the gap brings the stretch on the two chips of points 1 to 6 too rests on the counts given there, and why the chips of the result were spared is open.

## Why the prediction was wrong

**Removed, -8.2.** The 36 products went, but those left are not all at 0.2267: the second chunk is 57.5 without any half clock, not 57.1. What it saves is 7.8. (The isolated spacing that the prediction takes from the Trainium skill, "TensorE: Matmul & The Clock Gate", section "Back-to-back issue gap", is 215.8 ns by the formula there, not 215.7, with the same estimate of 7.8 us; the products measured here take 226.7 or 233.3 ns.)

**When the tiles come, and the walk, +9.2.** On core 2 nearly each step is within 0.2 us: tile 7 copied from 451.12 (451.0), the low part of unit 3 at 452.74 (452.65), the weight sums done at 486.1 (486.15), the low part of the first weights done at 489.99 (490.2), TensorE at 490.14 (490.3), the gap 7.92 (8.2). Over the cores the start is 9.6 late instead of 9.2, with up to 10.6: ScalarE copies tile 7 at 13.0 to 15.1 us behind the first chunk's start, 14.1 on average, and the walk had 13.5 for all. The runs confirm both halves of it, the landing (3.6 us by the residual loads) and ScalarE's order (4.8 us).

**The clock after the gap, +1.7.** It fell on all cores; 1.9 on average. The upper bound of 3.4 held.

**Inside the pairs, 0.** No idle time there on any core, so rival (c) did not happen. Nor did (a) or (b). But the same paragraph puts the third and fourth chunk at 0, and the third costs 0.5.

**What failed** is the price of a product, which the prediction takes as 0.2267 us for every product of the second chunk, and the 0 for the third chunk. Its terms measured make +4.2 where it said +2.7. Of the 1.5 between them 0.9 come from there: products that read a tile over `xq` cost 0.2333 us, and some right behind them are dearer too (an operand's place was never asked about, and no row of before in this stage has an operand there). 0.4 come from the start, which the prediction walked on one core where the tiles land 0.6 us sooner than on the mean of the eight, and 0.2 from the clock. The medians of the executions under 1200 us agree with the +4.2, at +3.9. The ratio's middle of +6.8 is 2.6 above that, and this comes from which executions it holds: six of the changed kernel at 1210.1 to 1211.9 us, each with a clock of 0.97 on two cores, are in it, and none like them of the kernel before. With the six, the means are 1198.5 and 1191.9 us, a ratio of 1.0056; without them the difference is 3.8. That the clock could fall to 0.81 for 160 us behind the gap was in no rival: (d) had a longer half clock or late loads, and its 1197 is near the median by luck: the half clock cost 0.2 more than forecast, and the tiles landed 0.6 later on average. On three other chips the price of the fall to 0.81 is some 20 us. On the chips of the result itself this was no oftener than before (15 of 41 executions over 1200 us against 12 of 40), and in the profiled one the stretch starts at 789 us, 5 us behind gaps of 1.4 and 1.8 us at the place of the gap of [rows 8], not at the new one.

## What to carry to other kernels

Work moved to idle engines is free only from the moment its data is there: walk the chain from the landing, not from the busy share. A gap of TensorE has to be charged more than its length: here 1.9 us of half clock, and on some chips 20 us more. Filling one that can't be removed took both away. When a saving ends in a wait, look for what in the chain can be reordered before giving the saving up: the same products with another order of loads, copies and waits, and one tile at another place, gave -6.8 us instead of +4.

## What the runs showed of the hardware

- With a gap of TensorE of 8 us the granted clock (1.00 is 2.4 GHz) is 0.50, 1.2 GHz, for 7 to 10 us, some of it still in the gap. On three chips (kernels with a gap of 3 to 9 us) it was then 0.81 for some 160 us, on four to six cores of the profiled executions, from 1 to 7 us behind the half clock. The Trainium skill ("TensorE: Matmul & The Clock Gate", section "Seeing it yourself") has a whole die go to 13/16 (0.8125) once three of its cores run dense matmuls, and stay there while the load lasts. The level is the same, but these runs don't agree on the rest: in the run with everything together TensorE is busy for 99% of the slowest core's span, and all eight cores keep a mean clock of 0.998 to 1.000; and where the stretches come, they begin together on two cores of a die, often without the other two (cores 6 and 7 of the result), and end under full load.
- A product of 128x512 that reads its operand over `xq` costs 0.2333 us, others 0.2267, and those right behind it up to 0.2300 on average; moving the tile takes both away (tested in the third chunk).
- VectorE and GpSimd, both at work on f32 tiles in SBUF, slow each other: 0.68 to 1.77 us for 512 elements on VectorE, 1.3 to 3.4 on GpSimd.
